# Norms, residuals and the ends of projections by token tile and 512 columns, in a two-block transformer kernel

## The edit

- The input rows are loaded by halves of 1024 columns, the result stored by blocks of 512.
- Squares, residual adds and scaled rows go by token tile and mostly by 512 columns; token tile 0 has its own mean, deviation and reciprocal ahead of tile 1. GpSimd no longer takes a part of a residual.
- Norms 0 and 1 have no `xt`: both parts of the activation are made from PSUM, with the gain in the instruction. Norms 2 and 3 keep the eviction.
- The transposes go tile 0 first, then tile 1, and the PSUM banks they use differ.
- The last two chunks of out1's and out2's last block, and of both down projections, run all of token tile 0 before tile 1; in down bank by bank of 512 columns, each with its own signal.
- In the up projections every second half runs its 256-column matmuls first, so that runs of one size are sixteen long.
- `keep_busy(n)` runs n matmuls whose result is not used.

```diff
-                for kk, kt in enumerate(kts):
-                    for ft in range(4):
-                        mmul(dst[:, BLOCK * ft:BLOCK * (ft + 1)], w_hi[...], a_hl[...], start=first and kk == 0, stop=False, ...)
-                pe.wait_ge(lo_ready, hh + 1 + 16 * r)
-                for kk, kt in enumerate(kts):
-                    for ft in range(4):
-                        mm = mmul(dst[:, BLOCK * ft + S:BLOCK * (ft + 1)], w_lo[...], a_hi[:, kt, :], ...)
-                return mm
+                if hh % 2 == 0:
+                    rounded()
+                    return remaining()
+                remaining()
+                return rounded()
...
-                                pe.wait_ge(hi_ready if layout == "M" else lo_ready, hh + 1 + 16 * r)
+                                pe.wait_ge(hi_ready if layout == "M" and half == 0 else lo_ready, hh + 1 + 16 * r)
...
+            def by_tokens(name, pair):
+
+                for t in range(TT):
+                    for c in (2, 3):
+                        for half in range(2):
+                            hh = 2 * (pair.m0 + 4 + c) + half
+                            if t == 0:
+                                pe.wait_ge(lo_ready, hh + 1)
+                            kts = [KC * K_ORDER[name][c] + 2 * half + kk for kk in range(2)]
+                            mm = half_T(main(1), hh, kts, False, c == 3 and half == 1, (t,))
+                            if t == 1:
+                                mm.then_inc(w_used, 1)
+                    if t == 0:
+                        mm.then_inc(sem(f"{name}_first"), 1)
...
+            def keep_busy(n):
+
+                for _ in range(n):
+                    mmul(main(0)[:, 512:768], ident, con[:, 0:256], start=True, stop=True, skip_group_check=True)
...
             pairs("out2")
-            norm(3, range(0, 4))
+            pe.wait_ge(epi_done, blocks_before("up2") - 1)
+            keep_busy(11)
+            turn(3, 0, range(4))
+            turn(3, 1, range(4))
```

On VectorE, the split of a norm and the end of the kernel:

```diff
+                reciprocal(p, 1)
+                normed_block(p, 0)
+                if shift is not None:
+                    evict(0)
+                normed_block(p, 2)
...
+                for k in range(KT // 2):
+                    if shift is not None and k + 1 < KT // 2 and k > 0:
+                        evict(k + 1)
+                    lows(k)
+                    if shift is not None and k == 0:
+                        evict(1)
+                    for h in halves.get(k, ()):
+                        lead(name, (h,))
...
+                for n in range(4):
+                    dve.wait_ge(sem(f"end_sq{t}"), n + 1)
+                    if n == 3:
+                        post_mean(E_SS, t, 2 + t)
+                    cols, at = slice(BLOCK * n, BLOCK * (n + 1)), D * t + BLOCK * n
+                    v.tensor_tensor(y[:, t, cols], ps[:, at:at + BLOCK], g_row[:, cols], ALU.mult).then_inc(sem("y_gated"), 1)
+                post_rstd(2 + t)
+                dve.wait_ge(sem("y_gated"), 1 + 4 * (t + 1))
+                for c in range(4):
+                    add_gated(t, 2 + t, c).then_inc(sem("x_out"), 1)
```

More of the change, by code:

```diff
@@ L472, in _ @@
             for t in range(TT):
-                for half in range(2):
-                    cols = slice(D // 2 * half, D // 2 * (half + 1))
-                    sp.wait_ge(sem("x_new"), 5 + 2 * t + half)
+                for n in range(4):
+                    cols = slice(BLOCK * n, BLOCK * (n + 1))
+                    sp.wait_ge(sem("x_out"), 4 * t + n + 1)
                     sp.dma_start(out[t * P:(t + 1) * P, cols], x[:, t, cols]).then_inc(sem("stored"), 16)
-            sp.wait_ge(sem("stored"), 16 * 2 * TT)
+            sp.wait_ge(sem("stored"), 16 * 4 * TT)
         @block.scalar
@@ L555, in residual_sums @@
[L555 to L574, removed]
-                for k in range(KT // 2):
[L576 to L579, removed]
@@ new lines, in _, with square, square_of_x, deviation @@
+            flat = xt.rearrange("p k s -> p (k s)")
+            def square(src, at, total):
+                n = src.shape[-1]
+                return nc.scalar.activation(flat[:, at:at + n], src, ACT.Square, accum_out=sm(total))
+            def square_of_x(p, t, j, cols):
+                square(x[:, t, cols], D * t + cols.start, N_SS + 8 * p + 4 * t + j).then_inc(sem(f"sq{p}{t}"), 1)
+            def deviation(p, t):
+                act.wait_ge(sem("ms_ready"), 2 * p + t + 1)
+                nc.scalar.activation(sm(SD + 2 * p + t), sm(MS + 2 * p + t), ACT.Sqrt).then_inc(sem("sd_ready"), 1)
@@ new lines, in normed_part, with norm @@
+            def normed_part(p, c):
+                act.wait_ge(sem("rstd_ready"), 2 * p + 2)
+                cols = slice(BLOCK * c, BLOCK * (c + 1))
+                nc.scalar.activation(hn[:, 1, cols], x[:, 1, cols], ACT.Copy, scale=sm(RSTD + 2 * p + 1)).then_inc(sem("hn_act"), 1)
+            def norm(p, name, halves, scale=None):
+                normed_part(p, 1)
+                normed_part(p, 3)
+                for k in range(KT // 2):
+                    if scale is None:
+                        act.wait_ge(sem("xt_ready"), 8 * (p - 2) + k + 1)
+                        ins = nc.scalar.activation(a_hi[:, 2 * k:2 * k + 2, :], xt[:, 2 * k:2 * k + 2, :], ACT.Copy)
+                    else:
+                        act.wait_ge(sem("turned"), 8 * p + k + 1)
+                        for kk in range(2):
+                            kt = 2 * k + kk
+                            ins = nc.scalar.activation(a_hi[:, kt, :], turn_bank(p, k)[:, S * kk:S * (kk + 1)], ACT.Copy,
+                                                       scale=scale[:, kt:kt + 1])
+                    ins.then_inc(act_hi, 1)
+                    for h in halves.get(k, ()):
+                        lead(name, (h,))
@@ L704, in all_columns @@
                 nc.scalar.activation(c_row[:], c_row[:], ACT.Silu).then_inc(sem("c_act"), 1)
[L706 to L709, removed]
+            act.wait_ge(sem("x_loaded00"), 16)
+            square_of_x(0, 0, 0, slice(0, D // 2))
+            act.wait_ge(sem("x_loaded10"), 16)
+            square_of_x(0, 1, 0, slice(0, D // 2))
+            deviation(0, 0)
+            act.wait_ge(sem("x_loaded11"), 16)
+            square_of_x(0, 1, 1, slice(D // 2, 3 * D // 4))
+            first_columns()
+            deviation(0, 1)
+            act.wait_ge(sem("cols_ready"), 1)
+            lead("in1", range(1))
+            norm(0, "in1", {0: (1,), 2: (2,), 4: (3,)}, colA(A_ATTN, KT))
             def rest1_out():
@@ L943, in _ @@
             for t in range(TT):
[L944 to L952, removed]
+                for n in range(4):
+                    if t == 1 and n == 3:
+                        act.wait_ge(w_used, down_end("down2"))
+                    else:
+                        act.wait_ge(sem("down2_bank"), 4 * t + n + 1)
+                    at = D * t + BLOCK * n
+                    square(ps[:, at:at + BLOCK], at, E_SS + 4 * t + n).then_inc(sem(f"end_sq{t}"), 1)
+                act.wait_ge(sem("post_ms"), 3 + t)
+                nc.scalar.activation(sm(P_SD + 2 + t), sm(E_SS + 4 * t), ACT.Sqrt).then_inc(sem("post_sd"), 1)
         @block.vector
@@ L1026, in last_epi @@
                 epi(PH[name], 1, i, i, 0)
[L1028 to L1049, removed]
@@ L1051, in norm, with mean_square @@
-            def norm(p, name, halves, scale, shift=None, before=None):
-                f = FILL[name]
-                dve.wait_ge(sem("sd_ready"), p + 1)
-                v.reciprocal(sm(RSTD + 2 * p, 2), sm(SD + 2 * p, 2)).then_inc(sem("rstd_ready"), 1)
-                dve.wait_ge(sem("rstd_ready"), p + 1)
-                for half in range(2):
-                    cols = slice(D // 2 * half, D // 2 * (half + 1))
-                    v.tensor_scalar(hn[:, 0, cols], x[:, 0, cols], sm(RSTD + 2 * p), None, ALU.mult).then_inc(sem("hn_dve"), 1)
+            def mean_square(p, t, n=4):
+                dve.wait_ge(sem(f"sq{p}{t}"), n)
+                link(v.tensor_reduce(sm(SS + 2 * p + t), sm(N_SS + 8 * p + 4 * t, n), AX_X, ALU.add))
+                v.tensor_scalar(sm(MS + 2 * p + t), sm(SS + 2 * p + t), 1.0 / D, EPS, ALU.mult, ALU.add).then_inc(sem("ms_ready"), 1)
@@ L1506, in _, with gated_out @@
             split_mixed("out2", yT_conv, range(0, 4), 4)
+            def gated_out(t, j, blk):
+                cols = slice(BLOCK * j, BLOCK * (j + 1))
+                return v.tensor_tensor(y[:, t, cols], main(blk)[:, BLOCK * t:BLOCK * (t + 1)], g_row[:, cols], ALU.mult)
             def epi_gated(ph, blk, i0, i, r):
                 j = 2 * i0 + blk
-                dve.wait_ge(sem("post_sq"), 2 * j + 2)
+                for t in range(TT):
+                    dve.wait_ge(sem(f"post_sq{t}"), j + 1)
@@ new lines, in _ @@
+            dve.wait_ge(sem("post_sq0"), 4)
+            post_mean(P_SS, 0, 0)
+            gated_out(0, 3, 1).then_inc(sem("y_gated"), 1)
+            post_rstd(0)
```

(129 more changed lines are left out.)

270 lines of the change are left out of this document (151 added, 119 removed).

## What the kernel has to compute

```python
# block 1
z = rmsnorm(x, attn_norm_g) @ w_in                    # norm 0, then "in1"
x = x + concat([y_pool, y_attn], -1) @ w_out          # "out1"
x = x + conv_ffn(rmsnorm(x, ffn_norm_g), ...)         # norm 1, "up1", "down1"
# block 2
h = rmsnorm_2(x, mix_pre_w) * (1 + sc_m) + sh_m       # norm 2, then "in2"
y = hybrid_mixer(h, ...)                              # ends with "out2"
x = x + g_m * rmsnorm_2(y, mix_post_w)
h = rmsnorm_2(x, ffn_pre_w) * (1 + sc_f) + sh_f       # norm 3, then "up2"
y = conv_ffn_2(h, ...)                                # ends with "down2"
x = x + g_f * rmsnorm_2(y, ffn_post_w)
```

## Baseline

| what | value |
|---|---|
| time, median of 3 (lowest, highest) | 2283.77 us (2283.19, 2285.8) |
| profiled execution: time, its span | 2283.57 us, 2281.7 us |
| busy: TensorE, VectorE, ScalarE | 2232.4, 1611.2, 1138.0 us |
| chain of waits: TensorE's share | 94% |
| TensorE waiting for the norms' scaled rows (`hn`), four norms in all | 27.1 us, longest 12.2 us |
| the same wait at the start and at norm 2 | 4.99 us, 5.76 us |
| first projection matmul of in1 begins | 17.65 us |
| norm 1: transposes begin, first up1 matmul begins | 376.77 us, 380.42 us |
| norm 2: last down1 result's residual begins, transposes begin | 1114.36 us, 1120.08 us |
| mean granted TensorE clock, 1095 to 1140 us and 1515 to 1550 us | 0.92, 0.80 |

### One profiled run, no edit

How to read it: one execution, slowest core, us unless ns; L and a number is a source line. 1 busy time by engine, 2 the same in 40 slices (tenths; PEclk the granted TensorE clock), 3 DMA queues, 4 the chain that set the end, 5 groups by cost and what they waited for, 6 DMA issues and landing times.

```text
span 2281.7 us, 32478 instructions
## 1 busy us (share of the span) xinstructions
PE 2232.4 (98%) x12452; PEld 1949.5 (85%) x12452; DVE 1611.2 (71%) x1866; ACT 1138.0 (50%) x1361; POOL 76.2 (3%) x49
## 2 busy tenths in 40 slices
PE   7999999999999999999899999979999999999998
PEld 7879887888888888888798999868888888888886
DVE  5579677788888867767755676777888666665555
ACT  5454544555555555444536445545455555554444
POOL 0005200000000000000000110000000000000000
PEclk9999999999999999999999999989999999999999
DMA  8657375788878756878475445765877655555553
GB/s 306 221 170 259 129 258 209 247 286 282 285 275 287 264 188 222 312 264 312 166 253 184 166 153 170 251 221 187 293 278 274 206 193 189 184 184 203 186 200 111
DMA packets 194852, 515.03 MB, mean 226 GB/s; under 512 B 16362, under 2 KB 18362, under 8 KB 170570
## 3 DMA queue, kind: packets, MB, share of 16 engines
q1 hardware_dynamic: 190169, 511.51, 64.8%
q10 hardware_dynamic: 4592, 2.25, 0.3%
HBM read 511.61 MB, written 2.11 MB: 225 GB/s over the span
## 4 chain that ended last, share of the span: by engine, by line
PE 94%; DVE 3%; ACT 1%; issue 0%; DMA 0%; POOL 0%; DVEq 0%; ACTq 0%
PE ps L1666 28%; PE ps L1624 16%; PE ps L1626 16%; PE ps L1625 16%; PE ps L1671 15%; DVE w_lo L971 1%; PE ps L1771 1%; PE ps L1938 1%; DVE region L1072 1%; ACT w_hi L498 0%; DVE region L1207 0%; ACT region L572 0%; DVE x L1529 0%; DMA region<-in_attn_norm_g 0%; PE ps L1855 0%
## 5 line engine op out<-in xcount | busy, mean ns | idle before, releaser
L971 DVE TENSOR_TENSOR w_lo<-raw,w_hi 128x1024 fp32r<-128x1024 f32 x768 | 954.5, 1251 | 606.3 <-ACT w_hi L498 605.6
L498 ACT ACTIVATE w_hi<-raw 128x1024 fp32r<-128x1024 f32 x768 | 810.2, 1059 | 933.3 <-PE ps L1626 497.0
L1666 PE MATMUL ps<-a_hl,w_hi 128*128 128x512 f32 x2816 | 706.7, 393 | 0.1
L1666 PEld LDWEIGHTS ps<-a_hl,w_hi 128*128 128x128 f32 x2816 | 507.7, 189 | 91.2 <-issue 0.8
L1624 PE MATMUL ps<-w_hi,a_hl 128*128 128x512 f32 x1280 | 500.9, 391 | 2.2 <-DVE a_hl L1085 2.2
L1625 PE MATMUL ps<-w_lo,a_hl 128*128 128x512 f32 x1280 | 498.5, 389 | 0.0
L1626 PE MATMUL ps<-w_hi,a_hl 128*128 128x512 f32 x1280 | 498.4, 389 | 0.0
L1671 PEld LDWEIGHTS ps<-a_hl,w_lo 128*128 128x128 f32 x2816 | 384.2, 191 | 27.4
L1671 PE MATMUL ps<-a_hl,w_lo 128*128 128x256 f32 x2816 | 392.7, 283 | 0.0
L1624 PEld LDWEIGHTS ps<-w_hi,a_hl 128*128 128x128 f32 x1280 | 240.4, 188 | 54.1 <-issue 4.5
L1626 PEld LDWEIGHTS ps<-w_hi,a_hl 128*128 128x128 f32 x1280 | 240.4, 188 | 50.3
(11 more groups left out here) (183 smaller groups left out, 822.5 us busy)
## 6 DMA issues: line engine op xcount, KB each, us to landing
raw<-in_w_up SPq DMA_DIRECT2D x176, 1024.0 KB, 5.1
raw<-in_w_mod SPq DMA_DIRECT2D x96, 1024.0 KB, 5.2
raw<-in_w_in SPq DMA_DIRECT2D x88, 1024.0 KB, 5.2
raw<-in_w_down SPq DMA_DIRECT2D x88, 1024.0 KB, 4.9
raw<-in_w_out SPq DMA_DIRECT2D x32, 1024.0 KB, 5.7
x<-in_x SPq DMA_DIRECT2D x2, 1024.0 KB, 6.5
region<-gate_rows ACTq DMA_DIRECT2D x2, 1024.0 KB, 7.6
out_x<-x SPq DMA_DIRECT2D x4, 512.0 KB, 2.7
```

The lines of the kernel that those rows point to most:

```text
L498: nc.scalar.activation(w_hi[:, hh % HL_SLOTS, :], raw[:, n % RAW_SLOTS, half * HALF:(half + 1) * HALF], ACT.Copy).then_inc(hi_ready, 1)
L971: v.tensor_tensor(w_lo[:, hh % HL_SLOTS, :], raw[:, n % RAW_SLOTS, half * HALF:(half + 1) * HALF], w_hi[:, hh % HL_SLOTS, :].bitcast(F32), ...
L1666: mmul(dst[:, BLOCK * ft:BLOCK * (ft + 1)], w_hi[:, hh % HL_SLOTS, columns(kk, ft)], a_hl[:, kt, :, :].rearrange("p l s -> p (l s)"), star ...
```

## Measured

New time over old: 0.9955, so close to no change.

The changed kernel took 2274.06 us (median of 5 runs, 2272.52 to 2276.21) against 2284.23 us before (5 runs on the same chip, 2283.19 to 2285.8): a ratio of 0.9955, 95% interval 0.994 to 0.9969, so 10.2 us faster. The profiled execution took 2274.06 us with a span of 2271.8 us (before 2281.7).

What follows compares the result with a forecast made beforehand. TensorE was taken to bound the kernel, with 94% of the chain of waits. Terms 4 + 4 + 2 + 2 + 2.5 + 2.5 = 17 us, less about 1 for filler and finer instructions, gave 16: 2268 us, range 2259 to 2276.

Steps and rivals of the forecast that it cites:

- the term for norm 2: Pause at the third norm, ahead of in2: 9.4 us, should gain 1.5 to 2.5 us, entered as 2.
- a stall of 1 us: After the third and fourth norm: about 1 us already taken off for VectorE's work a half.
- The start: Start to first projection matmul, 17.65 us: gain 2 to 3 us, as the split reads PSUM directly; entered as 2.5.
- Runs of sixteen in the up projections: Up projections: half of the switches between 512 and 256 columns go, about 4 us over 352 halves.
- The rival feared: Up projections' odd halves need low weights 1.84 us earlier; VectorE 0.2 us late in 176 halves costs 35 us; slower 0.03.
- Tail: After the last matmul: loses a 1.02 us square, and 2.48 us of adds overlap the stores; gain 2.5 us.
- Norm 1: Pause at the second norm, ahead of the first up projection: 7.8 us, should gain about 2 us.
- Norm 3: Fourth norm, last output matmul to first up matmul: 16 us falls to 11.5 to 12, a gain of 4.
- VectorE's 2.9 us of work a half: After the third and fourth norm: VectorE's eviction, split and weight half together come to 2.9 us a half.

## Afterwards

### Why the prediction was right in direction and too large in size

The forecast was 2268 us (2259 to 2276), 16 us faster; the kernel took 2274.06, inside the range, and gained 10.2. The step that failed is the term for norm 2: a shorter pause was counted as time gained, less a stall of 1 us, and the stretch became 2.3 us longer. The start was over-estimated as well. The terms one by one, expected and measured, in stretches cut at the last matmuls of out1, down1, out2 and down2. (The pauses of norms 2 and 1, put at 9.4 and 7.8 us, are 9.7 and 7.9 between these cuts and the next projection's first matmul; that changes no term.)

- **Runs of sixteen in the up projections: 4 us, measured 3.5.** Two halves take 5.567 us instead of 5.587, in each of 176 pairs. With the old order alone put back, the stretch with the first up projection took 739.05 instead of 737.3 us and the whole kernel 2276.44 instead of 2274.06 (2.4 us in the medians, whose runs lie up to 4.5 us apart). The rival feared, VectorE too late with the low weights of the odd halves, did not appear: TensorE's list shows no such wait in the up projections.
- **Tail: 2.5, measured 2.4** (9.9 to 7.5 us behind the last matmul).
- **Norm 1: 2, measured 2.7**, with the clock held: the stretch from out1's end to down1's became 4.4 us shorter, and 1.75 of that is the order in the up projection. Where the same code met a low clock it gave 1.1.
- **Norm 3: 4, measured 3.0** (749.05 to 744.3 us, less 1.75). The clock fell in up2's first half; in five other executions (the same code there, more filler or none) the stretch took 743.5 to 743.7 us, which makes 3.6 to 3.8.
- **Start: 2 to 3, measured 0.7** (0.1 to 1.1 over the five executions with this code). The first split was ready 1.5 us sooner (15.96 instead of 17.50 us), but the three filler matmuls behind the transposes ran at the low clock and held TensorE until 17.08. Without any filler the start was another 0.9 us shorter.
- **Norm 2: 1.5 to 2.5, measured -2.3.** The pause did get 3.1 us shorter. But the first four halves of in2 go along with VectorE's evictions, splits and weight halves of the norm, and the fifth half's low weights stand behind all of them on VectorE. The fifth half began 23.2 us after down1's end before, 24.1 after the change, and 23.3 in three other executions with the clock held. Nothing was left of the gain in the pause. The prediction had the clue, VectorE's 2.9 us of work a half, and took off 1 us for it, as if it struck once. VectorE's work a half was the same before. What it missed is that VectorE's whole stretch, from its first eviction to the fifth half's low weights, decides, and that the change made it longer: it began 3.0 us sooner and took 18.8 us instead of 14.9. Of the 3.9 us more, 1.14 is the low weights of one more half, which were made ahead of the norm before, 0.78 a block of scaled rows and a wait behind it, and 1.92 a wait for transposes, of which 1.08 stayed where the clock held.

From the fifth half to out2's end the kernel before took 385.4 us, three executions with a held clock also 385.4, and the changed kernel, whose clock fell behind the wait of 2.15 us, 386.8. That is the rest of the 2.3 us: 0.9 up to the fifth half, 1.4 behind it.

**The main cause of the outcome**: the kernel became 10.2 us faster because TensorE's stream in the up projections became shorter by 3.5 us, the tail by 2.4 us, and norms 1 and 3 by 2.7 and 3.0 us; it became only that much faster because at norm 2 VectorE, not the pause, sets when in2's fifth half can start. The last is shown by two edits: with VectorE's evictions of norm 2 made 0.19 us shorter each (one instruction instead of two, with one column group's gain and shift for both), the fifth half came 0.74 us sooner after the transposes ahead of it, four times as much; with enough filler to hold the clock in in2's first halves, the fifth half came 23.3 us after down1's end, where it came with less filler and a held clock. The order of sizes was put back by itself; the gains of the tail and of norms 1 and 3 are read from the traces, and no run took one of them back by itself.

The clock as the rows show it: granted 1.00 until 1115 us, 0.50 from 1116 to 1119, in2's 256-column matmuls 0.213 us apart there and 0.12 after it. The Trainium skill ("TensorE: Matmul & The Clock Gate", section "What's actually happening") names two states of the gate, half and full, 1.2 and 2.4 GHz, and nothing between them; the trace agrees, as all slices between 0.50 and 1.00 are those in which it changed.

What stays open: why the clock falls in one execution of a code and not in another. The changed kernel's spread goes with it (2272.52 us at a mean granted clock of 0.998, 2276.21 at 0.996), but only one execution of each kernel has a trace. Open is also what in2 would gain with the second half's low weights made ahead of the norm again, or with the fifth half's moved ahead of splits that it doesn't need (TensorE asks for five of the eight there): no run changed that order on VectorE.

### What to carry to other kernels

A pause of the bounding engine is worth what is left of it at the next place where that engine waits: follow both engines until they are in step again, here to the fifth half behind the pause, before counting it. If the engine that ends the pause also feeds the next stretch without slack, count what the change moves into that engine's stretch (here 1.14 us for a weight half that had been made earlier), and take work off it. Filler matmuls paid here where they ended before the data were ready, and not where they ended after it: at norm 1 they gave 2.0 us where the clock held (0.4 where it fell all the same), at the start they cost 0.9.

### What the runs showed of the hardware

- A change of the moving size costs TensorE time: alternating eight matmuls of 512 and eight of 256 columns takes 2.793 us, and in runs of sixteen 2.784 us a half.
- The low clock can come when TensorE is at work again: it fell at 1115.9 us, after 1.9 us of waiting that ended at 1115.65, and was back at 1.00 at 1119.3, all of that in useful matmuls.
- One instruction of 512 columns from PSUM took VectorE 0.80 us and two of 256 columns 0.99 us together, so that joining them saves a fifth and not the half.
- ScalarE loaded a second table (1.28 us) once its first function was a square and its next a square root; with the root's table loaded first, both used one. The Trainium skill ("ScalarE activation tables: per-element evaluation and per-set limits", section "What a function is on this engine") says that functions of different sets are one load of 1283 ns apart; the trace agrees with 1.28 us.
